# Negated maxima from VectorE, whole copies by ScalarE and low parts by GpSimd in the attention steps of a hybrid decoder layer

**Profile.** How to read it: one execution, slowest core, us unless ns; L and a number is a source line. 1 busy time by engine, 2 the same in 40 slices (tenths; PEclk the granted TensorE clock), 3 DMA queues, 4 the chain that set the end, 5 groups by cost and what they waited for, 6 DMA issues and landing times.

```text
span 621.6 us, 12010 instructions
## 1 busy us (share of the span) xinstructions
PE 583.8 (94%) x4922; PEld 448.7 (72%) x4922; DVE 245.8 (40%) x618; ACT 198.9 (32%) x429; POOL 179.8 (29%) x118
## 2 busy tenths in 40 slices
PE   7999999999999999999899999999999999887793
PEld 5997887799999888856679998666566656454441
DVE  6225453582116711387732155323322423221117
ACT  6444445533324261534635321112111211101113
POOL 1444344173268422421433301111121111201014
PEclk9999999999999999999999999999999999989988
DMA  9655443421121112003788599999999999999985
GB/s 332 206 158 181 139 128 108 136 70 44 62 70 35 36 69 70 1 2 127 274 316 305 176 363 365 354 418 419 419 421 417 421 418 420 421 420 419 417 314 226
DMA packets 50489, 150.63 MB, mean 242 GB/s; under 512 B 8552, under 2 KB 29760, under 8 KB 38274
## 3 DMA queue, kind: packets, MB, share of 16 engines
q1 hardware_dynamic: 45840, 141.67, 60.5%
q0 software_dynamic: 4528, 8.15, 3.5%
q10 hardware_dynamic: 66, 0.03, 0.0%
HBM read 141.69 MB, written 16.27 MB: 254 GB/s over the span
## 4 chain that ended last, share of the span: by engine, by line
PE 70%; DVE 10%; DMA 7%; SPq 7%; issue 3%; ACT 2%; POOL 0%; DVEq 0%; ACTq 0%
PE bank L752 29%; PE bank L776 9%; PE bank L1164 7%; DMA w<-in_expert_w_dram 6%; PE bank L1140 6%; PE bank L1118 6%; SPq L616 3%; SPq L622 2%; PE bank L1064 2%; SPq L619 2%; PE bank L1078 1%; DVE Dm L1781 1%; PE bank L1058 1%; DMA raw<-in_w_in_dram 1%; PE bank L1034 1%
## 5 line engine op out<-in xcount | busy, mean ns | idle before, releaser
L1486 POOL TENSOR_TENSOR wlo<-raw,whi 128x1024 fp32r<-128x1024 f32 (+1 forms) x38 | 90.9, 2392 | 167.5 <-ACT whi L1187 167.5
L752 PE MATMUL bank<-whi,hHi 128*128 128x256 f32 (+2 forms) x320 | 97.4, 304 | 3.7 <-DVE cacc L1681 1.4
L752 PE MATMUL bank<-whi,hLo 128*128 128x256 f32 (+2 forms) x320 | 94.2, 295 | 0.0
L752 PE MATMUL bank<-wlo,hHi 128*128 128x256 f32 (+2 forms) x320 | 94.1, 294 | 0.0
L1187 ACT ACTIVATE whi<-raw 128x1024 fp32r<-128x1024 f32 (+1 forms) x38 | 40.3, 1061 | 82.6 <-PE bank L752 80.4
L752 PEld LDWEIGHTS bank<-whi,hHi 128*128 128x128 f32 x320 | 60.8, 190 | 7.1 <-DVE cacc L1681 1.8
L1140 PE MATMUL bank<-w,xT 128*64 128x256 f32 x512 | 59.6, 386 | 5.2 <-DMA w<-in_expert_w_dram 5.2
L1591 POOL DMA_INDIRECT yd<-oy,dst x15 | 15.1, 1009 | 165.5 <-DVE oy L2120 165.5
L1118 PE MATMUL bank<-w,xT 128*64 128x256 f32 x512 | 58.2, 380 | 5.0 <-issue 3.6
L752 PEld LDWEIGHTS bank<-whi,hLo 128*128 128x128 f32 x320 | 60.7, 190 | 1.4
L752 PEld LDWEIGHTS bank<-wlo,hHi 128*128 128x128 f32 x320 | 60.9, 190 | 1.1
(11 more groups left out here) (354 smaller groups left out, 914.4 us busy)
## 6 DMA issues: line engine op xcount, KB each, us to landing
w<-in_expert_w_dram SPq DMA_DIRECT2D x44, 2048.0 KB, 23.8
raw<-in_w_in_dram SPq DMA_DIRECT2D x24, 512.0 KB, 3.9
w<-in_expert_w_dram SPq DMA_DIRECT2D x8, 1024.0 KB, 10.9
yd<-zt SPq DMA_DIRECT2D x8, 512.0 KB, 5.1
raw<-in_w_out_dram SPq DMA_DIRECT2D x8, 512.0 KB, 3.5
yt<-yd SPq DMA_DIRECT2D x4, 1024.0 KB, 9.0
raw<-in_w_in_dram SPq DMA_DIRECT2D x6, 520.0 KB, 7.6
X<-in_x_dram SPq DMA_DIRECT2D x4, 512.0 KB, 6.0
```

The costliest lines, as they stand in the source:

```text
L752: m = pe.matmul(o, l, r, start=(at == 0 and c == 0 and i == 0), stop=(at == parts - 1 and kc == chunks[-1] and i == 2), skip_group_check=True)
L1486: pool.tensor_tensor(part(wlo[g % 2], g), part(raw[g % 3], g), part(whi[g % 2], g).bitcast(F32), ALU.subtract).then_inc(wlo_done, 1)
```

**Timings so far.**

- time, median of 3 runs: 622.01 us (621.16 to 622.54)
- profiled execution: 623.39 us, span 621.6 us
- busy over the span: PE 583.8 us (94%), DVE 245.8, ACT 198.9, POOL 179.8
- attention stage, 261 to 313 us: PE busy 48.1 of 52 us, DVE 39.9, ACT 25.4, POOL 13.5
- retention product of VectorE, L1933: starts at 312.55 us, takes 1.22 us
- DMA, 430 to 500 us and 500 to 580 us: busy share 1.02 in both, 419 and 420 GB/s
- granted TensorE clock: 1.00 in every stretch from 261 to 500 us

**Computes.**

```python
def fox_attention(q, k, v, log_f):            # 4 heads of 64
    ...
    logits = einsum("bhqd,bhkd->bhqk", q_blk, k) * scale + c_blk[..., None] - c[..., None, :]
    logits = where(kpos[None, :] <= qpos[:, None], logits, -inf)
    p = softmax(logits, axis=-1)
    return einsum("bhqk,bhkd->bhqd", p, v)

def gated_delta_rule(...):                    # 4 heads of 128, the state is 4 x 128 x 128
    ...
    def step(state, inp):
        u = u0_i - einsum("bhcd,bhdv->bhcv", w_i, state)
        o = einsum("bhcd,bhdv->bhcv", q_i, state) + einsum("bhij,bhjv->bhiv", attn_i, u)
        state = state * exp(gl_i)[..., None, None] + einsum("bhcd,bhcv->bhdv", k_i, u)
        return state, o

mix = concatenate([o_fox, o_ret, o_gdn], axis=-1)
x = x + mix @ w_out                           # then a mixture of experts and a last norm
```

**Patch.** The score pass takes a minimum of values scaled by -1/8, so that its accumulator is already the negated, scaled maximum and the separate one-column product (L1866) is gone; the exponential then reads scores with that sign (scale -1). ScalarE copies a softmax output out of PSUM twice, once rounded (hHi) and once whole (foxF), and the second copy frees the bank. GpSimd subtracts the two to give hLo, which VectorE did from PSUM. GpSimd also forms state times decay (Stg) for chunks 1 and 2 of the state, and VectorE adds the new part in one pass in place of four. GpSimd's list is put in the order of the steps; its product for the retention (`or_done`) now stands behind the low part of the last softmax output.

```diff
@@ SBUF
+        foxF = at("foxF", [P, NFOX, P], R1 + 4 * KB)
+        Stg = at("Stg", [P, NH, P], R1 + 13 * KB)
@@ TensorE, before each tile of the first output part
-                wait_read(pe, ("fO", T + at))
+                pe.wait_ge(foxl_done, T + at + 1)
@@ ScalarE
-                        act.wait_ge(sx_ready, u + 1)
+                        wait_read(act, ("fS", k, i))
...
-                        act.activation(Pf[k % 2][i][:, 0:w], Sx[k % 2][i][:, 0:w], ACT.Exp, scale=HD ** -0.5,
+                        act.activation(Pf[k % 2][i][:, 0:w], Sx[k % 2][i][:, 0:w], ACT.Exp, scale=-1.0,
                                        bias=nmx[:, u:u + 1], accum_out=rs[:, u:u + 1]).then_inc(pe_ready, 1)
...
-                    act.activation(hHi[:, pr, t * P:(t + 1) * P], psum(name)[:, 0:P], ACT.Copy).then_inc(foxh_done, 1)
+                    act.activation(hHi[:, pr, t * P:(t + 1) * P], psum(name)[:, 0:P], ACT.Copy)
+                    release(act.activation(foxF[:, k - 2, :], psum(name)[:, 0:P], ACT.Copy), name)
...
+                    if c == 2:
+                        act.wait_ge(foxl_done, NFOX)
@@ GpSimd
-            for t in range(T):
-                wait_read(pool, ("o", t))
-                pool.tensor_tensor(gsq[t][:, :, :], kbg[:, t, :, :], kbg[:, t, :, :], ALU.mult).then_inc(sqr_done, 1)
-                if t == 0:
-                    pool.wait_ge(zg_done, 1)
-                if t < T - 1:
-                    by_heads(t)
-            for pr in range(NH // 2):
-                wait_read(pool, ("rB", pr))
-            pool.tensor_tensor(osq[:, :, :], oret[:, :, :], oret[:, :, :], ALU.mult).then_inc(sqr_done, 1)
-            pool.wait_ge(pf_ready, 2 * NFOX)
-            by_heads(T - 1)
+            def decayed_state(n):
+                wait_read(pool, ("Sp", n - 1))
+                decay = egl[:, 4 * n:4 * n + 4].unsqueeze(2).broadcast_to([P, NH, P])
+                pool.tensor_tensor(Stg[:, :, :], St[:, :, :], decay, ALU.mult).then_inc(stg_ready, 1)
+
+            for k in range(KSTEPS):
+                if k in OO:
+                    t = OO[k]
+                    if 1 <= t < T - 1:
+                        decayed_state(t)
+                    wait_read(pool, ("o", t))
+                    pool.tensor_tensor(gsq[t][:, :, :], kbg[:, t, :, :], kbg[:, t, :, :], ALU.mult).then_inc(sqr_done, 1)
+                    if t == 0:
+                        pool.wait_ge(zg_done, 1)
+                    if t < T - 1:
+                        by_heads(t)
+                if k == max(RT):
+                    for pr in range(NH // 2):
+                        wait_read(pool, ("rB", pr))
+                    pool.tensor_tensor(osq[:, :, :], oret[:, :, :], oret[:, :, :], ALU.mult).then_inc(sqr_done, 1)
+                if k >= 2:
+                    pr, t = FOX[k - 2]
+                    tk = slice(t * P, (t + 1) * P)
+                    wait_read(pool, ("fO", k - 2))
+                    pool.tensor_tensor(hLo[:, pr, tk], foxF[:, k - 2, :], hHi[:, pr, tk].bitcast(F32),
+                                       ALU.subtract).then_inc(foxl_done, 1)
+                if k == NFOX - 1:
+                    pool.wait_ge(pf_ready, 2 * NFOX)
+                    by_heads(T - 1)
             pool.tensor_tensor(mix[:, :, 256:GW], mix[:, :, 256:GW], oret[:, :, :], ALU.mult).then_inc(or_done, 1)
@@ VectorE
                         j = dve.tensor_tensor_reduce(out=Sx[k % 2][i][:, 0:w], in0=psum(name)[:, 0:w], in1=cB8[:, 2 * pr + i, 0:w],
-                                                     scale=1.0, scalar=-3.0e38, op0=ALU.add, op1=ALU.max,
-                                                     accum_out=mx[:, u:u + 1])
+                                                     scale=-float(HD ** -0.5), scalar=3.0e38, op0=ALU.add, op1=ALU.min,
+                                                     accum_out=nmx[:, u:u + 1])
                         release(j, name)
-                        dve.wait_ge(free[BANK[name][0]], BANK[name][1] + 1)
-                        dve.tensor_scalar(nmx[:, u:u + 1], mx[:, u:u + 1], -float(HD ** -0.5), None, ALU.mult).then_inc(sx_ready, 1)
...
-                        for h in range(NH):
-                            j = dve.scalar_tensor_tensor(out=St[:, h, :], in0=St[:, h, :],
-                                                         scalar=egl[:, 4 * n + h:4 * n + h + 1],
-                                                         in1=psum(name)[:, h * P:(h + 1) * P],
-                                                         op0=ALU.mult, op1=ALU.add)
+                        dve.wait_ge(stg_ready, n)
+                        j = dve.tensor_tensor(St[:, :, :], v4(name), Stg[:, :, :], ALU.add)
                     release(j, name)
...
-                if k >= 2:
-                    pr, t = FOX[k - 2]
-                    name = ("fO", k - 2)
-                    dve.wait_ge(foxh_done, k - 1)
-                    tk = slice(t * P, (t + 1) * P)
-                    release(dve.tensor_tensor(hLo[:, pr, tk], psum(name)[:, 0:P], hHi[:, pr, tk].bitcast(F32), ALU.subtract), name)
```

More of the change, by code:

```diff
@@ L409, in build @@
         rot_done = sem("rot_done")
-        sx_ready = sem("sx_ready"); pe_ready = sem("pe_ready"); pf_ready = sem("pf_ready"); foxh_done = sem("foxh_done"); gsq_read = sem("gsq_read"); scores_read = sem("scores_read")
+        pe_ready = sem("pe_ready"); pf_ready = sem("pf_ready"); foxl_done = sem("foxl_done"); stg_ready = sem("stg_ready"); gsq_read = sem("gsq_read"); scores_read = sem("scores_read")
         zg_done = sem("zg_done"); sqr_done = sem("sqr_done"); ssr_done = sem("ssr_done"); rtr_done = sem("rtr_done")
```

**Estimate beforehand.** TensorE was taken to bound the kernel around the change, busy 48 of 52 us in the attention stage. A gain of 1.8 us less a loss of 1.2 us gave 0.6 us: 621.3 us, range 619.2 to 623.2.

**After the run.** New time over old: 1.0028, so close to no change.

The changed kernel took 624.11 us (median of 7 runs, 623.78 to 624.59) against 622.14 us before, a ratio of 1.0028 with a 95% interval of 1.0018 to 1.0038: 1.7 us slower. I had forecast 621.3 us and most likely no clear change.

A forecast was written before the change was run, and what follows sets the result against it.

The forecast's parts named there:

- The relief of VectorE: Attention stage: VectorE loses 5.6 us of work, little of it on the path; last softmax output about 1.8 us earlier.
- GpSimd holding up VectorE: Attention stage: GpSimd's new products beside VectorE's softmax scaling give back some 0.3 us of the gain.
- the piece named: Near the stage's end: TensorE's 0.99 us wait for a low part goes, since ScalarE now frees that bank.
- The late product: Stage end: GpSimd's retention product ends at 313.7 us, not 308.8; retention step and two low parts slip 1.2 us.
- The rival named: Attention stage: TensorE hides VectorE's relief, GpSimd's new work holds VectorE up, 1.2 plus 0.5 us lost, 623.5 us; slower 0.16.
- From stage to kernel: Expert stage starts when the attention stage lets it, so a microsecond of stage counts as one of kernel.

**Why the prediction was wrong.**

**The main cause.** GpSimd's product for the retention was put behind the low part of the last softmax output. It ended at 312.6 us in place of 308.8 us, held up the last products of VectorE, and TensorE stood still for 3.46 us and then ran 12 matmuls at half clock, 4.57 us in place of 3.03 us. With this one product put back early and all else of the change kept, the kernel took 0.9982 of the time before (0.9973 to 0.9991); with it late it took 1.0028 (1.0018 to 1.0038), some 2.9 us more. In the attention stage the two are 2.98 us apart: TensorE resumed 1.40 us later, and its next 12 matmuls took 1.56 us longer. With nothing but the late product added to the kernel before, it took 1.0064 of the time (1.0050 to 1.0078).

Two steps of the prediction failed. It let the retention product hold up VectorE by 1.2 us and came to a net gain of 0.6 us; the way to that product's end was 1.3 us longer than its sum, and TensorE resumed 0.2 us late. And it put what TensorE's clock does after the longer wait at nothing; that was 1.54 us.

**The relief of VectorE: right in kind, too small in size.** The prediction let the last softmax output come 1.8 us earlier. From the stage's first score matmul to the matmuls of that output it took 48.38 us before and 46.04 us after, 2.34 us less. Of this, 1.29 us was won by the last scores of the stage, where the prediction had 1.0 to 1.3 us less 0.3 us for GpSimd holding up VectorE; that 0.3 us is not to be seen. The other 1.05 us is the piece named: a wait of 0.99 us of TensorE for a low part behind VectorE's 16-column product. That 16-column product took 1.26 us beside a product of GpSimd of 1.27 us, and 0.18 us in the changed kernel, where it was over before GpSimd's product began.

**The late product: right mechanism, mis-sized.** The prediction counted from ScalarE's copy of the last output to the end of the product 3.3 us: two copies, a subtraction of 0.4 us, a product of 2.37 us. It took 4.6 us, from 307.94 to 312.56 us. The subtraction took 0.77 us and the product 3.37 us. VectorE's two gating products lay beside them, from 307.68 to 310.31 us. GpSimd's product ends 2.25 us after the second of them, nearly as long after it as the 2.37 us that it took in the kernel before. The prediction used GpSimd's time from a stretch where VectorE was busy with nothing of this kind, and did not ask what would lie beside it at its new place. The Trainium skill says on the page SBUF — State Buffer, in SBUF: two separate sides, that GpSimd and VectorE share a pair of ports to SBUF, and that a VectorE instruction with two inputs in SBUF and a GpSimd instruction that reads SBUF hold it one at a time, for the whole instruction. The rows agree to 0.12 us: here, as in the kernel before with only the product made late (3.30 us from 311.25 us, gating from 311.09 to 312.30 us beside it), the product took its 2.37 us plus what was left of the gating, less 0.12 us. No run moved the gating away from the product, so this cause is read from the rows and not tested.

**Up to TensorE's next matmul the two cancel.** The forecast was 0.6 us earlier. The relief was 0.5 us larger, the product's way 1.3 us longer, and TensorE's matmul behind the wait came 0.2 us later, counted from the start of the stage.

**The half clock: not in the sum at all.** With the rest nearly cancelled, this is the larger part of the loss against the kernel before, 1.54 of 1.76 us. A gain ahead of a point that does not move is not merely lost there: it turns into standing still. The prediction's own numbers would have had TensorE stand still for some 2.1 us in place of 0.92 us, and it did not ask what the clock would do. The test was to fill the wait with matmuls that nobody reads and leave all other work alone: the 12 matmuls went back from 4.57 us to 3.02 us and the stage from 66.07 to 64.52 us. Filling 18 in place of 30, so that 1.47 us of standing still remain, did the same (3.03 us, 64.53 us), and brought 1.0024 down to 0.9991 on one chip. The page TensorE: Matmul & The Clock Gate of the Trainium skill describes this in What's actually happening: the clock depends on how busy the array has been, and the idle state is half rate. The runs agree at this place, with a granted clock of 1.00 behind waits of 0.92 and 1.47 us (three traces) and 0.50 behind waits of 2.82 and 3.46 us (three traces). But the length of one wait is not the whole rule: in two traces the clock also fell near 599 us with no wait of TensorE over 0.39 us in the 10 us ahead.

**The rival named.** The slower side was put down to GpSimd's many new instructions holding up VectorE while TensorE hid the relief, 623.5 us. The time was near that, but for another reason: with the retention product put back early, all of that new work is there and the kernel is faster than before by 1.1 us. The mechanism is there in small: of VectorE's two gating products, the one that began while GpSimd's last subtraction ran took 1.49 us, the other 1.22 us.

**From stage to kernel: right where no wait was filled.** A microsecond of the stage was taken for one of the kernel. Stage and kernel moved by 1.76 and 1.7 us in the changed kernel, by -1.22 and -1.1 us with the product put back early, by 3.23 and some 3.5 to 4 us with nothing but the late product. This holds for medians of many runs; in single traces the part behind the stage took from 293.8 to 296.2 us.

**What stays open.** Both kernels with filled waits came out 0.8 and 1.1 us below what their stages explain, just outside their intervals. The start of the stage moves by 1 us between executions of one kernel, and the part behind it varies too; no run here tells whether the filling has a part in that.

**What to carry to other kernels.**

When an engine's list is put in a new order, look for the instruction in it that is needed soonest by others and ask what it now stands behind: here a product that could run some 3.7 us earlier waited for the last output of all, and more than undid the 2.3 us won by everything else. A time won ahead of a wait that does not move becomes standing still of TensorE, and that can cost a second time through the clock, more than the wait itself lost. Where two engines may hold each other up, take an instruction's duration from a row that has the same neighbour beside it.

**What the runs showed of the hardware that was not expected.**

- The moment at which the clock fell was not tied to the end of the wait. In one trace of the changed kernel it was still 1.00 for most of a microsecond after TensorE resumed at 315.19 us (0.59 from 316 to 317 us, 0.50 from 317 to 319 us, amid dense matmuls); in the other the fall came sooner, with 0.87 from 314 to 315 us where TensorE resumed at 314.13 us. With nothing but the late product it fell inside the wait, which ended at 317.19 us:

```profile
316.00:317.00 1.00, 0.00 (x0) 0.00 (x0) 1.00 (x2) 0.00 (x0) 1.00 (x1) 0.85 1.14 483
```

- The half clock is not special to this place. In the kernel before, among the experts, 32 matmuls took 5.03 us behind a wait of 2.69 us for a DMA, and 3.67 us behind one of 1.35 us. And near 599 us, behind short matmuls and with no wait over 0.19 us in the 10 us ahead, 16 matmuls took 5.37 us where the same took 3.65 us at 583 us. The trace of the changed kernel has this second fall too (its longest wait in the 10 us ahead is 0.39 us); the five other traces have a clock of 1.00 from 590 to 606 us. What decides it there, no run shows.

```profile
538.87 3.67 PE L1118 MATMUL bank<-w,xT 128*64 128x256 f32 x32 [1.35 <-DMA w<-in_expert_w_dram]
545.23 5.03 PE L1140 MATMUL bank<-w,xT 128*64 128x256 f32 x32 [2.69 <-DMA w<-in_expert_w_dram]
```

```profile
582.97 3.65 PE bank L1164 x16
...
598.71 5.37 PE bank L1164 x16
```

- Between products of two SBUF tiles on GpSimd and VectorE, the one that began second ended late. A GpSimd product of 128x1024 took 2.37 to 2.39 us where no such product of VectorE was under way when it began, and 3.30 to 3.38 us where one was. A GpSimd subtraction of 128x128 took 0.46 us against 0.77 us. The other way round, with the product put back early a VectorE product of 128x16 began at 306.49 us inside GpSimd's product, took 0.55 us in place of 0.18 us, and ended 0.03 us behind it.
